# Modulation rows on TensorE, the gated unit between projections, and a two-part output projection

## What was changed

The modulation columns of both inputs come from TensorE: the two conditions stand as two columns, each of eight items (a new layout of the same weights) is the moving operand of eight plain float32 products, and the result, two rows, is copied and turned back to columns. x is split in two halves; the context is modulated and split later, inside the projections. The projections take items 12 to 15 first; the gated unit's steps stand between later items, its tiles use the PSUM banks 6 and 7, and the projections use six banks instead of eight. Its stage and the two meetings around attention that followed and preceded it are gone, but for the one behind the projections. The gain and shift rows of the first layer norm are loaded at the end of the projections. The output projection splits its weights and its operand in high and low parts and takes three float32r products; the gated unit's share of it comes first, before the heads are turned, and two of its weight items are split during attention. The functions of the unit keep their arithmetic; their bodies are partly left out here.

```diff
-          + [x for n in range(2, 16) for x in (("abin", n), ("ada0", 6 + n))] + [("ada0", 22), ("ada0", 23)]
-          + [("about", n) for n in range(6)]
+AB_ORDER = [12, 13, 14, 15] + list(range(12))
+ABOUT_ORDER = [2, 0, 1, 5, 3, 4]
+STREAM = ([("adn", n) for n in range(8)] + [("abin", n) for n in AB_ORDER[:2]]
+          + [x for m in range(2, 16) for x in (("abin", AB_ORDER[m]), ("ada0", 6 + m))] + [("ada0", 22), ("ada0", 23)]
+          + [("about", n) for n in ABOUT_ORDER]
           + experts_and(0, [("ada1", n) for n in range(24)])
...
+    sgb = LN[:, 0:1024]
+    gg = ar2.get("gg", 2048, "p (t e) -> p t e", t=2)
+    lam = SM[:, 32:36]
...
+    def pe_start():
+        silu, mod_rows, rows_in, mod_cols = sg.here("silu", "mod_rows", "rows_in", "mod_cols")
+        def turn(q):
+            pe.wait_ge(*rows_in.at(q + 1))
+            for o in range(4 * q, 4 * q + 4):
+                t = pe.transpose(PS[:, 4, 2 * o:2 * o + 2], rows2[:, 128 * o:128 * o + 128], ident[0:2, 0:2])
+            t.then_inc(mod_cols.up(), 1)
+        pe.wait_ge(*silu.at(1))
...
+        for n in range(8):
+            wt = slot_of("adn", n).rearrange("p (c f) -> p c f", c=8)
+            pe.wait_ge(*loaded("adn", n))
+            for c in range(8):
+                t = mm(PS[0:2, n // 2, n % 2 * 256:n % 2 * 256 + 256], condT[:, c, :], wt[:, c, :], c == 0, c == 7)
+            t.then_inc(read_of("adn", n), 1)
+            if n % 2 and n > 1:
+                if n == 3:
+                    pe.wait_ge(fetched["const"], 16)
+                turn(n // 2 - 1)
+        turn(3)
     def act_start():
-        silu, x_in, x_hi = sg.here("silu", "x_in", "x_hi")
+        silu, x_in, x_hi, rows_in = sg.here("silu", "x_in", "x_hi", "rows_in")
+        act.wait_ge(fetched["prm"], 16)
+        act.activation(prm("cond"), prm("cond"), ACT.Silu).then_inc(silu.up(), 1)
...
-        act.wait_ge(*x_in.at(1))
-        act.copy(XH, hT).then_inc(x_hi.up(), 1)
-        act.wait_ge(*x_in.at(2))
+        for q in range(4):
+            act.wait_ge(*read_done("adn", 2 * q + 1))
+            act.copy(rows2[:, 512 * q:512 * q + 512], PS[0:2, q, :]).then_inc(rows_in.up(), 1)
+        act_hi(ab, "abin", AB_ORDER[0], 0)
+        for q in range(2):
+            act.wait_ge(*x_in.at(q + 1))
+            act.copy(XH[:, 4 * q:4 * q + 4, :], hT[:, 4 * q:4 * q + 4, :]).then_inc(x_hi.up(), 1)
...
     def dve_start():
-        silu, x_in, x_hi, x_lo = sg.here("silu", "x_in", "x_hi", "x_lo")
...
+        x_in, x_hi, x_lo, mod_cols = sg.here("x_in", "x_hi", "x_lo", "mod_cols")
         dve.wait_ge(fetched["prm"], 16)
...
+        both = PS[:, 4, 0:32].rearrange("p (o z) -> p z o", z=2)
+        for z, cols in enumerate((mod0[:, 0:16], modc)):
+            dve.tensor_tensor(cols, both[:, z, :], prm("ab0")[:, 0:16], ALU.add).then_inc(d.up(), 1)
         dve.wait_ge(*d.now())
-        dve_ada_end("ada0", 7, modc, prm("ab0")[:, 0:16], (8,))
-        dve_ada_end("ada0", 7, mod0[:, 0:16], prm("ab0")[:, 0:16], (8,))
+        for cols in (mod0, modc):
+            dve.tensor_scalar(cols[:, 8:16], cols[:, 8:16], 1.0, None, ALU.add).then_inc(d.up(), 1)
         dve.wait_ge(fetched["xT"], 16)
         dve.wait_ge(*d.now())
         for c in range(8):
             t = dve.tensor_scalar(hT[:, c, :], hT[:, c, :], mod0[:, 8 + c:9 + c], mod0[:, c:c + 1], ALU.mult, ALU.add)
-        t.then_inc(x_in.up(), 1)
+            if c % 4 == 3:
+                t.then_inc(x_in.up(), 1)
+        dve_lo(ab, "abin", AB_ORDER[0], 0)
+        for q in range(2):
+            dve.wait_ge(*x_hi.at(q + 1))
+            c = slice(4 * q, 4 * q + 4)
+            dve.tensor_tensor(XL[:, c, :], hT[:, c, :], XH[:, c, :].bitcast(F), ALU.subtract).then_inc(x_lo.up(), 1)
...
+    def dve_unit_norm():
...
+    def pe_unit_mix():
+        v, mixed = sg.here("unit_v", "unit_mixed")
+        pe.wait_ge(fetched["sguw"], 16)
+        for tb in range(2):
+            pe.wait_ge(*v.at(tb + 1))
+            for g4 in range(4):
+                sl = slice(g4 * 128, (g4 + 1) * 128)
+                t = mm(PS[:, 6 + tb, sl], sguw[:, g4, :], gv[:, tb, sl], True, True)
+            t.then_inc(mixed.up(), 1)
...
+    def dve_unit_gate():
...
+    def pe_unit_turn():
+        u, turned = sg.here("unit_gated", "unit_turned")
+        for tb in range(2):
+            pe.wait_ge(*u.at(tb + 1))
+            transpose4(6 + tb, lambda j: gu[:, tb, j * 128:(j + 1) * 128]).then_inc(turned.up(), 1)
+    def act_unit_hi():
+        turned, u_hi = sg.here("unit_turned", "unit_hi")
+        for tb in range(2):
+            act.wait_ge(*turned.at(tb + 1))
+            act.copy(UH[:, :, tb * 128:(tb + 1) * 128],
+                     PS[:, 6 + tb, :].rearrange("p (g q) -> p g q", g=4)).then_inc(u_hi.up(), 1)
...
     def pe_ab():
...
         pe.wait_ge(*x_lo.at(2))
         pe.wait_ge(fetched["rope"], 16)
-        for n in range(16):
-            hi, lo = ab.of(n)
+        for m, n in enumerate(AB_ORDER):
+            hi, lo = ab.of(m)
             pe.wait_ge(*read_done("abin", n))
+            if n == 4:
+                pe.wait_ge(*x_lo.at(3))
             if n == 8:
                 rotate(15)
             for i, z, b, r in ab_of(n):
                 H, L = (XH, XL) if z == "x" else (YH, YL)
-                if i >= 8:
-                    was = AB_GROUPS[i - 8][3]
-                    pe.wait_ge(*(evac.at(i - 7) if was is None else sin.at(was + 1)))
-                out = PS[:, i % 8, 0:256]
+                if i >= 6:
+                    was = AB_GROUPS[i - 6][3]
+                    pe.wait_ge(*(evac.at(i - 5) if was is None else sin.at(was + 1)))
+                out = PS[:, i % 6, 0:256]
                 t = projT3(hi, lo, b, H, L, out) if n < 8 else projR3(hi, lo, b, H, L, out)
                 t.then_inc(group.up(), 1)
                 if r:
                     rotate(r - 1)
...
+            if m == 8:
+                pe_unit_mix()
+            if m == 11:
+                pe_unit_turn()
...
     def act_ab():
...
+        def hi(m):
+            act_hi(ab, "abin", AB_ORDER[m], m, *(group.at(AB_ENDS[m - 2]) if m >= 2 else ()))
+        for m, n in enumerate(AB_ORDER):
+            if m + 1 < 16:
+                hi(m + 1)
+            if m == 2:
+                act_context()
...
+            if m == 6:
+                act_unit_roots()
+            if m == 12:
+                act_unit_hi()
...
     def dve_ab():
...
-        dve_lo(ab, "abin", 0, 0)
         dve.wait_ge(fetched["rope"], 16)
-        for n in range(16):
-            if n == 0:
-                dve_lo(ab, "abin", 1, 1)
+        for m, n in enumerate(AB_ORDER):
+            if m == 0:
+                dve_lo(ab, "abin", AB_ORDER[1], 1)
             else:
-                dve_ada("ada0", 7 + n, CR[:, :], mod0)
+                dve_ada("ada0", 7 + m, CR[:, :], mod0)
+            if m == 2:
+                dve_context()
             for r in range(16):
                 if n < 8 and r + 1 in (2 * n, 2 * n + 1) or n == 8 and r == 15:
                     rotate(r)
+            if m == 5:
+                dve_unit_norm()
+            if m == 7:
+                dve_unit_v()
+            if m == 9:
+                dve_unit_gate()
+            if m == 13:
+                dve_unit_lo()
...
     def pool_ab():
...
-        x_lo, = sg.here("x_lo")
-        pool.wait_ge(*x_lo.at(2))
-        pool.dma_start(xs, x_d.rearrange("(t p) d -> p t d", p=128)).then_inc(fetched["x"], 16)
-        for n in range(2, 16):
-            pool_lo(ab, "abin", n, n)
+        x_lo, v = sg.here("x_lo", "unit_v")
+        for m in range(2, 16):
+            if m == 6:
+                pool.wait_ge(*x_lo.at(3))
+                pool.dma_start(xs, x_d.rearrange("(t p) d -> p t d", p=128)).then_inc(fetched["x"], 16)
+            pool_lo(ab, "abin", AB_ORDER[m], m)
+        pool.wait_ge(*v.at(2))
+        pool_ln(0)
     pool_start()
...
-    def pool_sgu():
-        pool.dma_start(sgb, rows_d[ROW_AT["sg"][0]:ROW_N].partition_broadcast(128)).then_inc(fetched["sgb"], 16)
...
     UNITS = [(h, qb) for h in range(8) for qb in range(2)]
     NU = len(UNITS)
+    def about_hi(m):
+        n, (out_hi,) = ABOUT_ORDER[m], sg.here("out_hi")
+        act.wait_ge(*loaded("about", n))
+        if m >= 2:
+            act.wait_ge(*about_end(m - 2))
+        act.copy(BO[m % 2][0], slot_of("about", n)).then_inc(out_hi.up(), 1)
+    def about_lo(m):
+        n, (out_hi,) = ABOUT_ORDER[m], sg.here("out_hi")
+        dve.wait_ge(*out_hi.at(m + 1))
+        dve.tensor_tensor(BO[m % 2][1], slot_of("about", n), BO[m % 2][0].bitcast(F), ALU.subtract).then_inc(
+            read_of("about", n), 1)
+    def about_end(m):
+        part, y = sg.here("part_done", "y_done")
+        return y.at(2 * (m // 3) + 2) if m % 3 == 2 else part.at(2 * (m // 3) + m % 3 + 1)
...
     def pe_attention():
...
                                   ALU.mult).then_inc(oc.up(), 1)
+            if step == NU:
+                about_lo(0)
...
```

(165 more changed lines are left out.)

112 lines of the change are left out of this document (18 added, 94 removed).

## What the kernel has to compute

```python
sh1, sc1, g1, sh2, sc2, g2 = split(silu(c) @ ada_w + ada_b, 6)       # 1024 wide each
csh1, csc1, ...            = split(silu(c_ctx) @ ada_w + ada_b, 6)
hx = xs * (1.0 + sc1) + sh1           # 256 x 1024
hc = cs * (1.0 + csc1) + csh1         # 256 x 1024

def mixer_ab(hx, hc, w_in, w_out, ...):
    q_x, k_x, v_x, gu_x, gv_x = split(hx @ w_in)    # 1024, 1024, 1024, 512, 512
    q_x, k_x = apply_rope(q_x), apply_rope(k_x)
    k_c, v_c = split(hc @ w_in[:, keys and values])
    o_x = softmax attention of 8 heads, a = p[0] - lam * p[1], over 512 keys
    a_x = head_rms(o_x, norm_g, lam_init)
    g_x = spatial_gate(gu_x, gv_x, ...)
    return concatenate([a_x, g_x]) @ w_out          # 1536 -> 1024

def spatial_gate(gu, gv, ln_g, ln_b, w_s, b_s):
    u, v = gelu(gu), layer_norm(gelu(gv), ln_g, ln_b)
    return u * (einsum('gpq,bnqgc->bnpgc', w_s, v) + b_s)
```

## Where the time went without the edit

| | us |
|---|---|
| time before, median (lowest to highest) | 2858.19 (2853.77 to 2860.67) |
| profiled execution, its time | 2858.51 |
| profiled execution, its span | 2857.2 |
| busy: PE, PEld, DVE, ACT, POOL | 2455.6, 2203.0, 1932.1, 1292.7, 522.2 |

### One profiled run, no edit

One profiled execution on the slowest core, in us unless ns is written; L12 is line 12 of the kernel. 1 busy time (PEld: TensorE's weight loads), 2 busy tenths in 40 slices (PEclk: granted clock), 3 DMA queues, 4 the chain that ended last, 5 costly groups with the idle time before them and its releaser, 6 DMA issues.

```text
span 2857.2 us, 47483 instructions
## 1 busy us (share of the span) xinstructions
PE 2455.6 (86%) x18966; PEld 2203.0 (77%) x18966; DVE 1932.1 (68%) x3450; ACT 1292.7 (45%) x2183; POOL 522.2 (18%) x315
## 2 busy tenths in 40 slices
PE   0997878689999999987687799999999869767786
PEld 0994478689999999766587699999999659656685
DVE  7857388966666666554698866666666564566975
ACT  1234243855454545434436754554544344345313
POOL 1440035012112111000062011111111000012310
PEclk9997989989999999998899899999999989778898
DMA  7551234256666666542343366666666535132200
GB/s 277 197 195 78 88 119 133 90 177 213 216 221 218 212 216 212 198 165 101 133 148 103 114 215 215 211 211 218 219 212 223 173 119 191 47 106 96 89 1 15
DMA packets 64490, 456.03 MB, mean 160 GB/s; under 512 B 7152, under 2 KB 7280, under 8 KB 10768
## 3 DMA queue, kind: packets, MB, share of 16 engines
q1 hardware_dynamic: 60480, 438.40, 43.6%
q0 software_dynamic: 3792, 14.61, 1.5%
HBM read 451.93 MB, written 1.05 MB: 159 GB/s over the span
## 4 chain that ended last, share of the span: by engine, by line
PE 64%; DVE 19%; ACT 9%; issue 5%; POOL 1%; DMA 1%; PEldq 0%; POOLq 0%; DVEq 0%; PEld 0%; ACTq 0%
PE PS L290 64%; ACT HI L1406 2%; ACT rows L1336 2%; DVE route L1233 1%; DVE route L1230 1%; DVE route L1240 1%; DVE route L1226 1%; DVE Y L2135 1%; DVE Cl L1433 1%; DVE LO L529 1%; POOL LO L535 1%; DVE TMP L328 1%; DVE route L1236 1%; DVE Y L2137 1%; ACT HI L1090 1%
## 5 line engine op out<-in xcount | busy, mean ns | idle before, releaser
L290 PE MATMUL PS<-h_part,HI 128*128 128x256 f32 x4800 | 900.0, 288 | 56.1 <-DVE LO L529 33.4
L290 PEld LDWEIGHTS PS<-h_part,HI 128*128 128x128 f32 x4800 | 779.1, 196 | 77.5 <-issue 36.6
L290 PE MATMUL PS<-h_part,LO 128*128 128x256 f32 x2400 | 687.4, 286 | 0.0
L290 PEld LDWEIGHTS PS<-h_part,LO 128*128 128x128 f32 x2400 | 469.9, 196 | 0.0
L1362 POOL TENSOR_TENSOR TMP<-TMP,gT 128x512 f16<-128x512 f16 x192 | 228.2, 1189 | 1091.3 <-DVE TMP L1354 1091.3
L290 PE MATMUL PS<-HI,Ch 128*128 128x512 f32 x1024 | 340.6, 414 | 23.9 <-DVE Cl L1433 23.9
L1406 ACT CAST HI<-ring 128x1024 fp32r<-128x1024 f32 x256 | 267.9, 1047 | 196.3 <-PE PS L290 196.3
L1542 DVE TENSOR_TENSOR LO<-ring,HI 128x1024 fp32r<-128x1024 f32 x200 | 244.8, 1224 | 111.3 <-ACT HI L1406 106.7
L1530 DVE TENSOR_TENSOR LO<-ring,HI 128x1024 fp32r<-128x1024 f32 x200 | 244.9, 1225 | 108.8 <-ACT HI L1090 108.8
L290 PE MATMUL PS<-LO,Ch 128*128 128x512 f32 x1024 | 317.2, 391 | 0.0
L290 PE MATMUL PS<-HI,Cl 128*128 128x512 f32 x1024 | 316.7, 391 | 0.0
(11 more groups left out here) (362 smaller groups left out, 3884.8 us busy)
## 6 DMA issues: line engine op xcount, KB each, us to landing
ring<-w_uv SPq DMA_DIRECT2D x200, 1024.0 KB, 4.9
ring<-w_ada SPq DMA_DIRECT2D x48, 1024.0 KB, 6.2
ring<-w_up SPq DMA_DIRECT2D x28, 1024.0 KB, 4.8
ring<-w_down SPq DMA_DIRECT2D x28, 1024.0 KB, 4.9
ring<-w_ad SPq DMA_DIRECT2D x24, 1024.0 KB, 5.0
ring<-w_abin SPq DMA_DIRECT2D x16, 1024.0 KB, 4.8
ring<-w_wq SPq DMA_DIRECT2D x16, 1024.0 KB, 4.9
ring<-w_min SPq DMA_DIRECT2D x16, 1024.0 KB, 4.9
```

Source lines behind the costliest of these rows:

```text
L290: return pe.matmul(out, lhsT, rhs, start=start, stop=stop)
```

## On the chip

| | before | changed |
|---|---|---|
| time, median of 4 runs, us | 2858.61 | 2813.86 |
| lowest to highest, us | 2853.77 to 2860.67 | 2812.73 to 2814.51 |
| profiled execution, its span, us | 2857.2 | 2811.4 |

The account below looks back on a forecast made before the run. Three stretches of the first 350 us were taken to set the end in turn: front minus 18, gated unit minus 11, output minus 13, together minus 42 us, giving 2816 us, range 2796 to 2838.

Parts of the forecast that it names:

- The front: Stretch before TensorE's first projection product: start moves from 66.9 us to near 48 us, 18 us saved.
- The rows: Modulation rows made on TensorE at the front: from about 8 us, they end near 38 us.
- the strongest way to end slower: TensorE at half clock in the front, then starved in the light projections: gains lost plus 10 us, about 2865 us.
- The gated unit: Between last projected tile and first scores: minus 19 us, with perhaps 8 us given back in the projections, net minus 11.
- TensorE's own mixing and turning: Gated unit's TensorE work placed inside the projections: adds 4 us there.
- the other 4 us: In the projections: eight light items in a row, six banks and a fuller VectorE cost perhaps 4 us.
- The output: Output projection: 34 us instead of 43, 6 us beside the head norm, 2 us for a meeting; net minus 13.
- Single-pass products of 512 columns: Output projection: 0.22 to 0.25 us each, 144 of them together 34 us instead of 43.
- the meeting that went: At the output projection: a meeting goes, minus 2 us.
- the price of two weight splits within attention: Weight splits for the output projection placed in attention, where VectorE sets the pace: about 4 us added.

## Afterwards

### Why the prediction was right

It forecast 2816 us, 42 us less; measured were 2813.86 us, 44.8 us less. The main cause is that three stretches of the first 350 us, each of which set the end, became shorter, by 17.2 us at the front, 19.6 us at the gated unit and 16.6 us at the output projection, and that only 11.3 us were given back, in the projections. Undoing parts confirms it: with the output projection in plain float32 again the kernel took 2827.9 us, with the modulation back on VectorE 2826.6 us, with the gated unit behind the projections and these in their old order 2825.5 us. These are 14, 13 and 12 us over the changed kernel, and 14.2, 13.7 and 11.2 us by the layer norm's first scaling in the traces. The third undoes two parts; with the gated unit alone put back behind the projections the kernel took 2817.2 us, 3.3 us more.

**The front, forecast at minus 18 us.** The first projection product came 17.2 us earlier, at 49.7 us. The rows ended at 40.4 us where 38 us was forecast, and what follows took 9.3 us instead of 10 us. That TensorE might run there at the half clock, the first half of what the forecast named as the strongest way to end slower, hardly came true: from 8 to 41 us its granted clock is recorded as 1.00, the higher level, 2.4 GHz. But the first eight records took 3.2 us, 0.40 us each against 0.22 us later, and the first 64 took 16.9 us against 14.0 us for the last 64; that is the late end of the rows, and why they were slow under a recorded clock of 1.00 stays open. Behind the rows TensorE stood still for 8.3 us, and its first projection products ran at a granted clock of 0.50, until some 54 us. What the prediction did not separate: with the modulation on VectorE, x in halves and the context later, the first product stood at 62.1 us. So TensorE brought 12.4 us, and 4.8 us came for the most part from taking the context and half of x out of the way; the first product moves by up to 1.7 us between traces of the same front, so these shares are rough.

**The gated unit, forecast at minus 19 us and plus 8 us in the projections.** From the last projected tile to the first scores there were 19.9 us before and 0.3 us after, so that term is right. The projections grew by 11.3 us, from 155.4 to 166.7 us, 3 us more than forecast. The 4 us for TensorE's own mixing and turning were 2.9 us. The step that was mis-sized is the other 4 us, for eight light items in a row, six banks and a fuller VectorE: they came to 8.4 us. With the unit behind them the projections took 158.0 us, 2.6 us more than before; there TensorE waited 6.7 us for the split of the weights, against 4.7 us before, and 0.3 us for a copied tile, so the light items in a row cost some 2 us or a little more and the banks next to nothing. The unit's steps between the items cost 8.7 us more (158.0 to 166.7 us), 5.8 us beyond TensorE's own products in them. Moved two or three items on, beside the heavy items, they cost 2.8 us (160.8 us), no more than these products, and the last tile came at 210.0 us instead of 216.4 us. So the 5.8 us arose beside the light items, whose pace is set by ScalarE's cast, GpSimd's split and VectorE's queue. The run with the old order and eight banks does not price the order: its projections took 163.3 us, but 8.4 us of them were one wait of TensorE for a tile that ScalarE copied late, because it stood waiting for VectorE to modulate the context.

How a short step becomes a long one is in the changed kernel's timeline. A two-column operation of VectorE took 2.94 us and a 256-column sum 4.80 us instead of 0.43 us, and both ended with a split that was running on GpSimd. The Trainium skill, SBUF — State Buffer, sections SBUF: two separate sides and Who interferes with whom, says that VectorE and GpSimd share a pair of ports as an exclusive lock, so that the second of the two waits until the first has finished. With that the trace agrees: the two operations ended 0.02 and 0.3 us behind GpSimd's, at 101.82 against 101.80 us and at 92.15 against 91.87 us. Two statistics operations of VectorE in the same split took 0.7 us each and were not held.

**The output, forecast at minus 17 us, and plus 4 us in attention.** From the last head kept to the layer norm's first scaling there were 55.3 us before and 38.7 us after, 16.6 us less. Single-pass products of 512 columns took 0.24 us, as forecast, so three take 0.72 us where one plain product takes 0.90 us. With plain products and no meeting the stretch was 54.3 us, so the meeting that went is worth 1 us and not 2 us. The step that failed is the price of two weight splits within attention: 4 us forecast, 0.4 us measured (53.2 against 52.8 us). Two casts on ScalarE and one of the two subtractions on VectorE stand there; the other subtraction stands in the head norm. Attention became shorter than before, 53.2 against 55.0 us. In the kernel before it began at half clock, since TensorE had been nearly idle in the gated unit: the granted clock was 0.50 from 225 to 245 us and 0.75 in its next 20 us. In the changed kernel it was 0.91 from 220 to 240 us. The other runs fit this: attention took 54.2 us with the unit behind the projections, where the clock was 0.66 and 0.75 from 219 to 229 us, and 55.2 us with the old order too, where it was 0.50 from 225 to 235 us. But it is not the idle stage alone. With the unit's steps later no stage stood ahead of attention, and it took 54.4 us at a clock of 0.54 and 0.78 from 215 to 225 us. The clock was not tried by itself, and what set it there stays open.

The misses, 3 us too little in the projections and 6 us too much in attention, went opposite ways, so the sum came out closer than its terms, and that is luck. The forecast's worst case does not add up: losing the 18 us of the front, the 11 us of the unit and 10 us more gives 2855 us from 2816 us, not 2865 us, and that would not have been slower than before. Of the two losses only small parts came: the rows were 2.4 us late and the projections 3 us longer than forecast.

### What to carry to other kernels

Price a change by the stretches that bound the end one after another, and look in each for the engine that is waited for: savings in different stretches added up here. When steps are hidden between other work, what counts is not their length but whose queue they enter. The same steps cost 8.7 us beside items that VectorE, ScalarE and GpSimd paced and 2.8 us beside items that TensorE paced. And a place where an engine waits for a load takes work almost free: the modulation and split of the context, 6.8 us of VectorE, cost nearly nothing there, and the projections were 6.6 us longer with it three items later. There it stood beside items whose tiles are rotated: ScalarE waited 9.9 us in its queue for VectorE, the copies behind that wait came late, and TensorE waited 7.9 us for one. So look also at what stands behind a moved step in the queue of every engine that takes part in it.

### What the runs showed of the hardware

An operation of VectorE on two columns took 2.94 us when it started during a two-input operation of GpSimd, and product-and-reduce operations of 1.14 us on VectorE took 5.5 to 5.7 us when they started just behind one of 4.7 to 5.2 us. They are held until GpSimd's operation ends, not slowed in proportion. Statistics operations in the same GpSimd operation took 0.7 us each and were not held.

The granted clock that a trace records need not be that of the first products: it stands at 1.00 from 8 us on in the changed kernel, while the first eight records took 0.40 us each and later ones of the same form 0.22 us.
